# Stick-breaking attention turned around: queries on the partitions, a reversed scan along the keys, transposed weights

## The edit

A unit is now a block of 128 queries on the partitions against up to 512 keys along the free axis. ScalarE makes sigmoid(-z) and sigmoid(z) from the scores; VectorE runs a product scan over sigmoid(-z), from the last key to the first, seeded by the column to the right of it, and multiplies sigmoid(z) by the scan shifted by one key. The weights then have queries on the partitions; TensorE transposes each 128 x 128 block into a second PSUM bank, ScalarE copies it out, and TensorE multiplies with the values block by block (128 output rows, with the values of the other head replaced by zeros, both heads adding into the same rows). The triangular and all-ones products, the split in high and low and GpSimd's carried sum are gone. A pass still has 24 units and 72 blocks; it takes 48 banks where it took 24.

```diff
--- before.py
+++ after.py
 def sb_units():
 
     out = []
-    for s in range(8):
-        out.append((0, 1, 7 - s, 0, s))
-        out.append((1, 1, 7 - s, 1, s))
-        if s % 2 == 0:
-            out.append((0, 0, 3 - s // 2, 2, s // 2))
-            out.append((1, 0, 3 - s // 2, 3, s // 2))
+    for t in range(NT):
+        n = t + 1
+        cuts = [(0, n)] if n <= 4 else [(n // 2, n - n // 2), (0, n // 2)]
+        for k, per in cuts:
+            for h in range(2):
+                out.append((h, t, k, per, k + per == n))
     return out
+
+
+SB_LEAD = 3
+
+
+def sb_order():
+
+    n = len(sb_units())
+    out, unit = [], 0
+    for x in range(SB_LEAD):
+        out.append(("s", x, unit))
+        unit += 1
+    for x in range(n):
+        out.append(("t", x, unit))
+        unit += 1
+        if x + SB_LEAD < n:
+            out.append(("s", x + SB_LEAD, unit))
+            unit += 1
+        if x:
+            out.append(("pv", x - 1, None))
+    out.append(("pv", n - 1, None))
+    assert unit == SB_BANKS
+    return out
+
+
+SB_BANKS = 48
...
-            vS = sb("vS", [P, NT, P], F32, s)
+            vS = sb("vS", [P, NT, MW], F32, s)
             vtS = sb("vtS", [P, T], F32, s)
-            triR = sb("neg_tri_r", [P, P], F32R, s)
-            xS = [sb(f"xS{n}", [P, HALF], F32, s) for n in range(4)]
-            spH = [sb(f"sb_soft_high{n}", [P, HALF], F32R, s) for n in range(3)]
-            spL = [sb(f"sb_soft_low{n}", [P, HALF], F32R, s) for n in range(3)]
-            aS = [sb(f"aS{n}", [P, HALF], F32, s) for n in range(3)]
-            accS = [sb(f"accS{n}", [P, HALF], F32, s) for n in range(4)]
+            wS = [sb(f"sb_keep{n}", [P, HALF], F32, s) for n in range(3)]
+            bS = [sb(f"sb_take{n}", [P, HALF], F32, s) for n in range(3)]
+            eS = [sb(f"sb_left{h}", [P, T + P], F32, s) for h in range(2)]
+            aS = [sb(f"sb_turned{n}", [P, HALF], F32, s) for n in range(3)]
+            zeroS = sb("sb_zero_row", [P, HALF], F32, s)
...
-            ahead = SB.w0 + 2
-            tiles(2, ahead)
-            with pool.Fori(0, SB.iters) as i:
-                for q in range(2):
-                    for k in range(3):
-                        n, slot = ahead + 3 * q + k, (ahead + 3 * q + k) % 2
-                        pool.wait_ge(w_landed[slot], i * 48 + 16 * (n // 2 + 1))
-                        pool.wait_ge(tile_done, i * 6 + (n - 1))
-                        split(slot, i * 6 + n)
-                    n0 = i * 48 + (24 * q + 4)
-                    pool.wait_ge(s_zero, i * 2 + (q + 1))
-                    for n in range(24):
-                        h, half, j, chain, step_ = SBU[n]
-                        c0 = sb_first(n)
-                        pool.wait_ge(s_sp, n0 + (n + 1))
-                        pool.wait_ge(s_tri, n0 + (n + 1))
-                        pool.wait_ge(s_acc, n0 + n)
-                        pool.nop(nofuse=True)
-                        if j:
-                            acc = accS[chain][:, c0:HALF]
-                            nc.gpsimd.tensor_tensor(acc, acc, xS[n % 4][:, c0:HALF], ALU.add).then_inc(s_acc, 1)
-                        else:
-                            nc.gpsimd.sem_inc(s_acc, 1)
...
-                    for n in range(24 + 2):
-                        if n < 24:
-                            c0 = sb_first(n)
-                            x = xS[n % 4][:, c0:HALF]
-                            act.wait_ge(unit_done, SB.unit(i, U + n) + 1)
-                            if q or n >= 4:
-                                act.wait_ge(s_lo, n0 + n - 3)
-                                act.wait_ge(s_acc, n0 + n - 3)
-                            else:
-                                act.wait_ge(s_lo, n0)
-                                act.wait_ge(s_acc, n0)
-                            act.nop(nofuse=True)
-                            nc.scalar.activation(x, bank[SB.bank(U + n)][:, c0:HALF], ACT.Abs).then_inc(s_abs, 1)
-                            act.wait_ge(s_abs, n0 + n + 1)
-                            nc.scalar.activation(x, x, ACT.Exp, scale=-1.0).then_inc(s_e, 1)
-                            act.wait_ge(s_e, n0 + n + 1)
-                            nc.scalar.activation(x, x, ACT.Ln, bias=1.0).then_inc(s_l, 1)
-                        if n >= 2:
-                            m = n - 2
-                            c0 = sb_first(m)
-                            act.wait_ge(s_tri, n0 + m + 1)
-                            if m >= 3:
-                                act.wait_ge(s_pv, n0 + (m - 2))
-                            else:
-                                act.wait_ge(s_pv, n0)
-                            b = SB.bank(U + m)
-                            nc.scalar.activation(aS[m % 3][:, c0:HALF], bank[b][:, c0:HALF], ACT.Exp)\
-                                .then_inc(unit_free[b], 1)
+
+                    def keep_take(n):
+                        h, t, k, per, own = SBU[n]
+                        b = SB.bank(U + s_score[n])
+                        act.wait_ge(unit_done, SB.unit(i, U + s_score[n]) + 1)
+                        act.nop(nofuse=True)
+                        nc.scalar.activation(wS[n % 3][:, 0:per * P], bank[b][:, 0:per * P], ACT.Sigmoid, scale=-1.0)\
+                            .then_inc(s_keep, 1)
+                        nc.scalar.activation(bS[n % 3][:, 0:per * P], bank[b][:, 0:per * P], ACT.Sigmoid)\
+                            .then_inc(unit_free[b], 1)
+
+                    keep_take(0)
+                    keep_take(1)
+                    for n in range(24):
+                        if n + 2 < 24:
+                            keep_take(n + 2)
+                        per = SBU[n][3]
+                        b = SB.bank(U + s_turn[n])
+                        act.wait_ge(unit_done, SB.unit(i, U + s_turn[n]) + 1)
+                        act.wait_ge(s_pv, n0 + max(n - 2, 0))
+                        act.nop(nofuse=True)
+                        nc.scalar.activation(aS[n % 3][:, 0:per * P], bank[b][:, 0:per * P], ACT.Copy)\
+                            .then_inc(unit_free[b], 1)
                     act.wait_ge(s_pv, n0 + 24)
...
-            def soft_parts(n0, n):
-                c0 = sb_first(n)
-                dve.wait_ge(s_sp, n0 + n + 1)
-                if n >= 3:
-                    dve.wait_ge(s_tri, n0 + (n - 2))
-                else:
-                    dve.wait_ge(s_tri, n0)
-                nc.vector.tensor_copy(spH[n % 3][:, c0:HALF], xS[n % 4][:, c0:HALF]).then_inc(s_hi, 1)
-                dve.wait_ge(s_hi, n0 + n + 1)
-                nc.vector.tensor_tensor(spL[n % 3][:, c0:HALF], xS[n % 4][:, c0:HALF],
-                                        spH[n % 3][:, c0:HALF].bitcast(F32), ALU.subtract).then_inc(s_lo, 1)
-
             link(nc.vector.memset(sQL[0][HD:P, :].bitcast(F32), 0.0))
             link(nc.vector.memset(sQL[1][0:HD, :].bitcast(F32), 0.0))
-            link(nc.vector.tensor_copy(triR[:, :], neg_tri))
+            link(nc.vector.memset(zeroS[:, :], 0.0))
+            link(nc.vector.memset(vS[:, :, HD:P], 0.0))
...
-                    dve.wait_ge(s_tri, n0)
-                    dve.wait_ge(s_acc, n0)
-                    for chain in range(4):
-                        r = nc.vector.memset(accS[chain][:, :], 0.0)
-                    r.then_inc(s_zero, 1)
-                    dve.wait_ge(s_zero, i * 2 + q + 1)
+                    dve.wait_ge(s_a, n0)
+                    for h in range(2):
+                        r = nc.vector.memset(eS[h][:, P:T + P:P], 1.0)
+                    r.then_inc(s_one, 1)
+                    dve.wait_ge(s_one, i * 2 + q + 1)
                     wait_done(dve, SB, i, J + 3)
-                    nc.vector.tensor_copy(vS[:, :, :].rearrange("p a b -> p (a b)"), pair[SB.slot(J + 3)])\
+                    nc.vector.tensor_copy(vS[:, :, :].rearrange("p t (s d) -> p t s d", s=3)[:, :, 0:3:2, :],
+                                          pair[SB.slot(J + 3)].rearrange("p (t s d) -> p t s d", s=2, d=HD))\
                         .then_inc(job_free[SB.slot(J + 3)], 1)
-                    for n in range(1, 24 + 1):
-                        if n >= 1:
-                            m = n - 1
-                            c0 = sb_first(m)
-                            dve.wait_ge(s_l, n0 + m + 1)
-                            x = xS[m % 4][:, c0:HALF]
-                            nc.vector.scalar_tensor_tensor(x, bank[SB.bank(U + m)][:, c0:HALF], 0.0, x,
-                                                           ALU.max, ALU.add).then_inc(s_sp, 1)
-                            soft_parts(n0, m)
-
-
+                    for n in range(24):
+                        h, t, k, per, own = SBU[n]
+                        w, lo, hi = per * P, k * P, (k + per) * P
+                        e = eS[h]
+                        dve.wait_ge(s_keep, n0 + n + 1)
+                        if n >= 2:
+                            dve.wait_ge(s_a, n0 + n - 1)
```

(124 more changed lines are left out.)

## The computation

```python
def stick_breaking(q, k, v):
    # A[t,s] = sigmoid(z_ts) * prod_{s<j<t} (1 - sigmoid(z_tj)), z = q.k / sqrt(d)
    ...
    def block(args):
        qblk, t0 = args
        z = jnp.einsum('bhqd,bshd->bhqs', qblk, kf)
        tq = t0 + jnp.arange(BLOCK)
        mask = kpos[None, :] < tq[:, None]
        log_keep = jnp.where(mask, jax.nn.log_sigmoid(-z), 0.0)
        after = lax.cumsum(log_keep, axis=3, reverse=True) - log_keep
        a = jnp.where(mask, jnp.exp(jax.nn.log_sigmoid(z) + after), 0.0)
        return jnp.einsum('bhqs,bshd->bhqd', a, vf)
```

## The kernel as it stood

| what | value |
|---|---|
| median of 3 runs | 2986.89 us (2985.53 to 4855.94) |
| the profiled execution | span 2980.6 us (own time not given apart from the three runs) |
| TensorE busy (PE) | 2870.9 us, 96% |
| VectorE busy (DVE) | 1507.4 us, 51% |
| ScalarE busy (ACT) | 947.7 us, 32% |
| GpSimd busy (POOL) | 803.3 us, 27% |
| chain that ended last | PE 86%, DVE 7%, ACT 2% |

### One profiled run, no edit

The page is one execution under the profiler, slowest core; times in us unless marked ns, Lnnn a source line. Parts: engine busy times, 40 slices in busy tenths (PEclk is TensorE's granted clock), DMA queues, the critical chain, the costliest instruction groups (busy, mean ns, idle before and its releaser), DMA issues.

```text
span 2980.6 us, 36188 instructions
## 1 busy us (share of the span) xinstructions
PE 2870.9 (96%) x13519; PEld 2235.7 (75%) x13536; DVE 1507.4 (51%) x1789; ACT 947.7 (32%) x1536; POOL 803.3 (27%) x498
## 2 busy tenths in 40 slices
PE   6999999999999999999999999999999999999998
PEld 5888885666577776778888888887787777877766
DVE  6454556644543336454334444333426665377764
ACT  4322226655600003231212211122224444254441
POOL 5312203422333331113332332331121111221225
PEclk8999999999999999999999999999999999999999
DMA  5200100000111111001111111111201001000023
GB/s 191 92 22 22 43 8 15 22 21 19 66 49 47 43 44 36 29 15 57 43 49 49 46 46 49 48 43 43 85 23 37 16 22 26 11 6 6 16 102 118
DMA packets 166337, 128.57 MB, mean 43 GB/s; under 512 B 19264, under 2 KB 150048, under 8 KB 165968
## 3 DMA queue, kind: packets, MB, share of 16 engines
q1 hardware_dynamic: 164816, 118.55, 13.2%
q10 hardware_dynamic: 1408, 8.50, 0.7%
HBM read 114.20 MB, written 12.65 MB: 43 GB/s over the span
## 4 chain that ended last, share of the span: by engine, by line
PE 86%; DVE 7%; ACT 2%; issue 1%; DMA 1%; POOL 1%; SPq 0%; ACTq 0%; DVEq 0%; POOLq 0%
PE ps L753 21%; PE ps L754 20%; PE ps L755 20%; PE ps L2854 2%; PE ps L2570 2%; PE ps L2694 2%; PE ps L2561 2%; PE ps L665 1%; PE ps L2492 1%; PE ps L2553 1%; PE ps L2462 1%; PE ps L2749 1%; DVE max_parts L2116 1%; PE ps L2950 1%; PE ps L2951 1%
## 5 line engine op out<-in xcount | busy, mean ns | idle before, releaser
L753 PE MATMUL ps<-NH,w_high 128*128 128x512 f32 (+2 forms) x1992 | 771.1, 387 | 13.8 <-POOL w_low L1111 8.0
L754 PE MATMUL ps<-NL,w_high 128*128 128x512 f32 (+2 forms) x1992 | 772.8, 388 | 0.0
L755 PE MATMUL ps<-NH,w_low 128*128 128x512 f32 (+2 forms) x1992 | 769.5, 386 | 0.0
L1109 POOL CAST w_high<-w_raw 128x1024 fp32r<-128x1024 f32 x193 | 208.9, 1082 | 1939.3 <-PE ps L755 1166.8
L1111 POOL TENSOR_TENSOR w_low<-w_raw,w_high 128x1024 fp32r<-128x1024 f32 x193 | 481.8, 2496 | 15.5
L753 PEld LDWEIGHTS ps<-NH,w_high 128*128 128x128 f32 x1992 | 376.4, 189 | 101.6 <-issue 10.7
L755 PEld LDWEIGHTS ps<-NH,w_low 128*128 128x128 f32 x1992 | 376.7, 189 | 76.8
L754 PEld LDWEIGHTS ps<-NL,w_high 128*128 128x128 f32 x1992 | 375.8, 189 | 77.3
L858 DVE TENSOR_TENSOR hT<-hT,ps 128x1024 f32<-128x1024 f32 x168 | 205.0, 1221 | 227.5 <-PE ps L755 227.5
L753 PE MATMUL ps<-act_high,w_high 128*128 128x512 f32 x352 | 141.5, 402 | 2.9 <-DVE act_low L1997 2.9
L755 PE MATMUL ps<-act_high,w_low 128*128 128x512 f32 x352 | 139.2, 396 | 0.0
(11 more groups left out here) (410 smaller groups left out, 5261.5 us busy)
## 6 DMA issues: line engine op xcount, KB each, us to landing
w_raw<-in_w_in SPq DMA_DIRECT2D x69, 512.0 KB, 3.8
w_raw<-in_w_up SPq DMA_DIRECT2D x44, 512.0 KB, 3.8
w_raw<-in_w_out SPq DMA_DIRECT2D x24, 512.0 KB, 3.4
w_raw<-in_w_down SPq DMA_DIRECT2D x22, 512.0 KB, 3.7
w_raw<-in_w_xkv SPq DMA_DIRECT2D x8, 512.0 KB, 5.6
x_in<-in_x SPq DMA_DIRECT2D x8, 512.0 KB, 9.2
residual_spill<-hT SPq DMA_DIRECT2D x1, 4096.0 KB, 13.6
hT<-residual_spill ACTq DMA_DIRECT2D x1, 4096.0 KB, 13.1
```

Of the source, the lines that this page charges most:

```text
L753: nc.tensor.matmul(o, wh, xh, start=start, stop=False)
L754: nc.tensor.matmul(o, wh, xl, start=False, stop=False)
L755: return nc.tensor.matmul(o, wl, xh, start=False, stop=stop)
L1109: nc.gpsimd.tensor_copy(WH[slot][:, :], w_raw[slot][:, :]).then_inc(w_high, 1)
```

## Forecast, written ahead of the run

TensorE was taken to bound the attention stage; three nearly equal engines would then need 41 us plus 5 of filling, 46 against 56.4 us a pass, saving 42 us in four passes: 2945 us, range 2908 to 2995.

## On the chip

The edit saved 1.6% of the run time.

| | before | after |
|---|---|---|
| median | 2986.21 us (4 runs, 2984.57 to 4855.94) | 2938.28 us (4 runs, 2937.16 to 2939.5) |
| span of the profiled execution | 2980.6 us | 2935.9 us |
| first attention pass, values copied to next dense product | 58.8 us | 45.8 us |
| mean granted TensorE clock, as a share of full speed | 0.986 | 0.981 |

The ratio is 0.9841, with a 95% interval of 0.9826 to 0.9855: 1.6% faster, 47 to 48 us, where 2945 us had been forecast. One of the four runs before took 4855.94 us and counts as slow, so the ratio compares the other three, with a median of 2985.53 us, with the four after.

A forecast was written before the change was run, and what follows sets the result against it.

The forecast's parts named there:

- TensorE bounds the stage before: Attention units of the kernel before: chain nearly all matmuls, 56.4 us a pass, 226 us in four, 7.6% of the time.
- TensorE needs 36 to 38 us a pass: New attention pass: transposes about 10 us, value products 16, scores about 9, masks and order some 10 to 12.
- ScalarE needs about 38 us: New attention pass: three activations a unit for four, about 0.6 us each for 512 columns, plus a fixed part in narrower units.
- The scan costs one to two elementwise passes: VectorE in the new pass: assumed without a row; with one multiply at 0.69 us, 26 to 38 us a pass.
- The rival of four passes: VectorE's scan costs four elementwise passes, about 2.8 us for 512 columns: 63 us a pass, about 3035 us; no separate chance.
- Three nearly equal engines need 41 us and 5 us of filling: New attention pass: TensorE, ScalarE and VectorE overlap incompletely, 41 us, plus 5 us to fill and drain the chain: 46 us.
- 10 us a pass, 42 us in all: Gain over four attention passes, 46 us against 56.4 each; dense products stay as they are and begin earlier by that much.
- A lower clock as a second way to slower: Weaker rival: TensorE is granted a lower clock when it waits between short matmuls; no size or separate chance given.

## Review

### Why the prediction was right, and what in it was not

The main cause of the outcome: one attention pass of four (24 units, one pair of heads) fell by 13.1 us, from 58.8 to 45.8, because TensorE's triangular and all-ones products and, with them, GpSimd's carried sum left the stage together. With these left out alone (one triangular product of 128 columns a unit stayed), the kernel before fell from 2984.6 to 2947.8 us, 37 of the 46 us down to the changed kernel's 2938.3. The gain ends where it does because VectorE's scan and multiply now set the pace: the 24 pairs run one behind the other for 39.7 of the 43.5 us that the units take.

**"TensorE bounds the stage before": right, but not the whole story.** The prediction read the chain of waits, found nearly only matmuls, and let a pass fall to the next bound of the new code. Leaving one of ScalarE's four activations out of the kernel before moved it from 2984.6 to 2981.0 us only, so TensorE did bind. But leaving only TensorE's sums out gave 2969.7 us, a gain of 15 us: a softplus chain on VectorE lay close behind, in which then a cast of 128x512 took 1.44 us beside GpSimd's addition. Leaving out the carried sum as well put the cast back to 0.43 us and gave 2947.8 us, 22 us more. The last 9.5 us to 2938.3 are the rest of the change, the whole new chain (three activations for four, a scan and a multiply on VectorE, transposes and block products on TensorE) against the old one less its sums. The split belongs to this order of removal; the carried sum alone was not taken away. The prediction said only that GpSimd leaves the stage, and gave that no price. It did not need one, as it priced the new chain from its own parts.

**TensorE needs 36 to 38 us a pass: right.** With the scan replaced by an elementwise addition TensorE bound, and the units took 37.8 us. The transposes were cheaper than the 0.14 us taken for one (0.11), the block products as read (0.22).

**ScalarE needs about 38 us: mis-sized.** Its busy time was 30.8 us. The prediction added the activations up at 0.6 us for 512 columns, and their durations do add up to about 35 us, but the two sigmoids of a unit are independent and start 0.49 us apart at 512 columns, while the activations before waited for each other and started 0.63 to 0.66 us apart. With one sigmoid left out the kernel took 2937.4 us, no change. The page "ScalarE: Activation LUTs" of the Trainium skill, section "What ACT_TABLE_LOAD costs", says that activations issued back to back overlap by about 93 ns; the trace comes near it, with 0.60 us of duration and 0.49 us from start to start, so 0.11 us of overlap.

**The scan costs one to two elementwise passes: right, and near the upper end.** No row before had a scan, so this was an assumption. It took 1.28 us for 512 keys, 1.84 times the multiply's 0.69. From 384 to 512 keys it grew by 0.267 us, 2.1 ns an element, where the multiply grew by 1.05 ns. The rival of four passes, with 3035 us, fell with that. The page "DVE: opcode table, instruction layouts, handler registers and perf-mode slots" of the Trainium skill, section "Datapath and trigger behaviour", states that the built-in scan runs at half throughput; the trace agrees.

**Three nearly equal engines need 41 us and 5 us of filling: a little too much.** The units took 43.5 us, not 46. Two engines were nearly equal, VectorE (busy 36.9 us, 1.2 of them the copy of the values) and TensorE (37.8 us when alone); ScalarE lay well below. They overlapped better than forecast: the first scan began 1.1 us after the start of the units, the scans and multiplies then ran for 39.7 us without one scan coming late, with 4.0 us of short gaps between scan and multiply, and 2.7 us followed behind the last multiply. So the 41 us were 39.7, and the 5 us were 3.8. The forecast had counted ScalarE as a third equal engine, so that this term came out close is in part luck. Issuing the multiply after the next scan changed nothing (2938.2 us).

**10 us a pass, 42 us in all: too small a term, and partly made up elsewhere.** Three passes gained 12.9 to 13.1 us and one 10.1. In that second pass TensorE stood for 2.7 us at the end of the loop's first turn, and its granted clock was then 0.52 over 3.4 us, nearly all of them at the lower level of 1.2 GHz; the other passes show no such pause, nor does the kernel before. The dense products behind the pause took 35.2 us where they took 33.4 elsewhere. So the forecast came out closer than its terms: without the pause and what followed it the change would have given about 5 us more (an estimate, from the 3.0 us that this pass gained less and the 1.8 us).

**A lower clock as a second way to slower: seen, and harmless inside the passes.** In the first pass the granted clock was 0.86 over the first 5.8 us, in which TensorE was busy for only 3.3, 0.85 over the next 6 and 1.00 from 468 us on. In the third it was 0.50 from 622 to 626 us, and the pass took 45.8 us all the same: the scans on VectorE kept their distances of 1.62 to 1.68 us for 384 keys and 2.02 to 2.08 for 512. Where TensorE sets the pace the lower level did cost: the dense products behind the pause took 1.8 us longer than the others.

### What to carry to other kernels

A chain of waits names the first bound, not the distance to the second: before pricing what an engine is spared, sum what each other engine and its slowed neighbours need in the same stretch. If a change takes an engine away that shares time with the next bound, price that too. Count independent instructions by their distance from start to start, not by their durations, and take a product scan on VectorE as about two elementwise passes (1.28 us against 0.69 here). Where a chain of waits changes between two engines, look at the distances of the work that would set the pace: if they do not grow in the stretch on the other engine, that engine is only level with it.

### What the runs showed of the hardware

- VectorE's cast of 128x512 from SBUF took 0.43 us with GpSimd idle and 1.44 us beside GpSimd's addition of 1.27 us. Its scalar_tensor_tensor with one input in PSUM took 0.69 us for 512 columns with the carried sum in place and without it. The subtraction of 384 columns, with both inputs in SBUF, took 0.56 us with GpSimd idle, and in the kernel before 1.51 us beside an addition:

```profile
482.32 1.43 POOL L1144 TENSOR_TENSOR accS<-accS,xS 128x512 f32<-128x512 f32 x1 [1.68 <-DVE xS L1873]
482.65 1.51 DVE L1836 TENSOR_TENSOR sb_soft_low<-xS,sb_soft_high 128x384 fp32r<-128x384 f32 x1
```

  The page "GPSIMD Engine Reference" of the Trainium skill, in its table of specifications, says that GpSimd shares its SBUF interfaces with VectorE and contends with instructions in a two-port mode or with two SBUF inputs; the trace agrees for the subtraction, which has two, and for the cast, if that ran in such a mode.
- TensorE stood for 2.67 us between the two turns of the loop in the changed kernel, in which it has 1584 matmuls and as many weight loads recorded for the stage's two turns, and did not in the kernel before, with some 1290 of each. All three variants of the changed kernel have the pause (2.7 to 3.0 us), and none of the variants of the kernel before has it. The wait in the kernel after and, behind it, its timeline:

```profile
PE ps L774 <- issue: 2.7, 1, 2.7
```

```profile
577.06 2.14 PE L2543 MATMUL ps<-sb_turned,vS 128*128 128x128 f32 x16
...
581.87 0.49 PE L774 MATMUL ps<-NH,w_high 128*128 128x512 f32 x1 [2.67 <-issue]
```

  The page "Runtime: NRT & Kernel Launch" of the Trainium skill, section "Instruction fetch mechanics", says that a taken branch to instructions outside the fetched window waits for them to be fetched; that would fit a longer loop body, and the DMA queue q8, which brings instructions, moved 1.36 MB where it moved 1.18. No run here tested it, so the cause of the pause stays open.
